# A hybrid attention layer: first loads in five pieces, and the keys' weights split ahead of the values'

### Which function is being tuned?

```python
def reference(x, g_mix, w_in, b_f, g_q, w_q_up, g_kv, w_kv_up, w_o,
              g_mlp, w_ff1, w_ff2, g_final):
    pos = jnp.arange(x.shape[1])
    for l in range(DEPTH):                      # DEPTH = 1, x is (1, 2048, 1024) float32
        h = _rmsnorm(x, g_mix[l])
        x = x + _hybrid_mixer(h, pos, w_in[l], b_f[l], g_q[l], w_q_up[l],
                              g_kv[l], w_kv_up[l], w_o[l])
        h2 = _rmsnorm(x, g_mlp[l])
        u = jnp.einsum('bsd,df->bsf', h2, w_ff1[l])
        x = x + jnp.einsum('bsf,fd->bsd', jnp.square(jax.nn.relu(u)), w_ff2[l])
    return _rmsnorm(x, g_final)

def _hybrid_mixer(h, pos, w_in, b_f, g_q, w_q_up, g_kv, w_kv_up, w_o):
    p = jnp.einsum('bsd,dc->bsc', h, w_in)      # the change acts on this product
    fq, fk, fv, f_logit, q_lat, kv_lat, k_rope_raw = jnp.split(p, IN_SPLITS, axis=-1)
...
```

### What was edited?

The first half-quarter of x, the query chunk 0 in three parts of 256 columns, and the other half-quarter come in five loads of 128 KB; each is split as it lands, and TensorE starts on a third of the chunk when it is there. For chunks 8 to 15 ScalarE and VectorE split the keys' columns first, TensorE waits for these alone (`wk_ready`), and for the values' ahead of the values' product. The variance of block 1 moves behind the last chunk, and the squares of the first x part behind chunk 1.

```diff
+    PIECES = 3
+    PIECE = W_Q // PIECES
@@ w_landed
-        return (wq_landed[i % Q_RAW], 16 * (i // Q_RAW + 1)) if i < KC else (...)
+        return (wq_landed[i % Q_RAW], 16 * (i // Q_RAW + (i % Q_RAW > 0))) if i < KC else (...)
@@ sync
+        def load_first_x(c):
+            sp.dma_start(x_sb[:, 0, c, :], io["x_own_t"][0, 0][:, c, :]).then_inc(first_x_landed[c], 16)
+
+        def load_first_w(j):
+            sp.dma_start(w_raw(0)[:, cols(j, PIECE)], io["w_q"][0][:, cols(j, PIECE)]).then_inc(first_w_landed[j], 16)
...
-        for i in range(2 * KC):
+        load_first_x(0)
+        for j in range(PIECES):
+            load_first_w(j)
+        load_first_x(1)
+        for i in range(1, 2 * KC):
@@ scalar, high_weight
-                nc.scalar.activation(wv[i - KC][0], w_raw(i)[:, W_KEYS:W_KV], ACT.Identity,
-                                     scale=gains[:, i - KC:i - KC + 1])
                 dst, width = wk_hi[:, i - KC, :], W_KEYS
             c = i % KC
             nc.scalar.activation(dst, w_raw(i)[:, 0:width], ACT.Identity, scale=gains[:, c:c + 1]
                                  ).then_inc(w_high, 1)
+            if i >= KC:
+                if i == 2 * KC - SHARED:
+                    act.wait_ge(q_chunk_done, KC)
+                nc.scalar.activation(wv[c][0], w_raw(i)[:, W_KEYS:W_KV], ACT.Identity, scale=gains[:, c:c + 1]
+                                     ).then_inc(wv_high, 1)
...
+        def first_high_x(c):
+            act.wait_ge(first_x_landed[c], 16)
+            nc.scalar.activation(act_hi[:, 0, c, :], x_sb[:, 0, c, :], ACT.Copy).then_inc(first_high, 1)
+
+        def first_high_w(j):
+            act.wait_ge(first_w_landed[j], 16)
+            nc.scalar.activation(wq[0][0][:, cols(j, PIECE)], w_raw(0)[:, cols(j, PIECE)], ACT.Identity,
+                                 scale=gains[:, 0:1]).then_inc(first_high, 1)
@@ scalar, the loop
+        first_high_x(0)
+        act.wait_ge(gains_landed, 16)
+        for j in range(PIECES):
+            first_high_w(j)
+        first_high_x(1)
+        for i in range(1, 2 * KC):
...
+            if i == 1:
+                nc.scalar.activation(square[:, 0], x_sb[:, 0, :, :], ACT.Square).then_inc(squared, 1)
@@ vector, low_weight
-                nc.vector.scalar_tensor_tensor(wv[c][1], w_raw(i)[:, W_KEYS:W_KV], gains[:, c:c + 1],
-                                               wv[c][0].bitcast(F32), ALU.mult, ALU.subtract)
-            nc.vector.scalar_tensor_tensor(lo, w_raw(i)[:, 0:width], gains[:, c:c + 1], hi.bitcast(F32),
-                                           ALU.mult, ALU.subtract).then_inc(w_ready, 1)
+            nc.vector.scalar_tensor_tensor(lo, w_raw(i)[:, 0:width], gains[:, c:c + 1], hi.bitcast(F32),
+                                           ALU.mult, ALU.subtract).then_inc(done, 1)
+            if i >= KC:
+                dve.wait_ge(wv_high, c + 1)
+                nc.vector.scalar_tensor_tensor(wv[c][1], w_raw(i)[:, W_KEYS:W_KV], gains[:, c:c + 1],
+                                               wv[c][0].bitcast(F32), ALU.mult, ALU.subtract).then_inc(w_ready, 1)
@@ vector, the loop
+        dve.wait_ge(first_high, 1)
+        first_low_x(0).then_inc(first_ready, 1)
+        for j in range(PIECES - 1):
+            first_low_w(j).then_inc(first_ready, 1)
+        first_low_w(PIECES - 1).then_inc(w_ready, 1)
+        dve.wait_ge(first_high, PIECES + 2)
+        first_low_x(1).then_inc(x_ready, 1)
+        for i in range(1, 2 * KC):
...
+            if i == 2 * KC - 1:
+                variance(("x", 1))
             if i in (KC + 3, KC + 5, 2 * KC - 1):
                 inverse(("x", 0), rstd[:, 0, :], ((i - KC - 3) // 2,))
-            if i == KC + 6:
-                variance(("x", 1))
@@ tensor
             for m in range(W_Q // P):
+                if c == 0 and m % 2 == 0:
+                    if m // 2 < PIECES - 1:
+                        pe.wait_ge(first_ready, 2 + m // 2)
+                    else:
+                        pe.wait_ge(w_ready, 1)
...
-            pe.wait_ge(w_ready, KC + c + 1)
+            pe.wait_ge(wk_ready, c + 1)
             pe.wait_ge(x_ready, QTR + c // XC + 1)
...
+            pe.wait_ge(w_ready, KC + c + 1)
             last = v_part(1, 0, c)
```

More of the change, by code:

```diff
@@ L198, in project @@
     trig_landed = [sem(f"trig_landed{i}") for i in range(2)]
+    first_x_landed = [sem(f"first_x_landed{i}") for i in range(XC)]
+    first_w_landed = [sem(f"first_w_landed{i}") for i in range(PIECES)]
+    first_high, first_ready = sem("first_high"), sem("first_ready")
     x_high, x_ready, squared, summed = sem("x_high"), sem("x_ready"), sem("squared"), sem("summed")
     w_high, w_ready = sem("w_high"), sem("w_ready")
+    wk_ready, wv_high = sem("wk_ready"), sem("wv_high")
     plain_done, plain_high = sem("plain_done"), sem("plain_high")
@@ L231, in w_landed @@
     def w_landed(i):
-        return (wq_landed[i % Q_RAW], 16 * (i // Q_RAW + 1)) if i < KC else (wkv_landed[(i - KC) % RAW], 16 * ((i - KC) // RAW + 1))
+        return (wq_landed[i % Q_RAW], 16 * (i // Q_RAW + (i % Q_RAW > 0))) if i < KC else (wkv_landed[(i - KC) % RAW], 16 * ((i - KC) // RAW + 1))
     def rope_raw(r):
@@ L385, in high @@
         def high(n, q):
-            act.wait_ge(x_landed[q], 16 * (n + 1))
+            act.wait_ge(x_landed[q], 16 * (n + (q > 0)))
             if n == 2:
@@ L399, in high_weight @@
             act.wait_ge(*w_landed(i))
-            if i == 0:
-                act.wait_ge(gains_landed, 16)
             if i < KC:
@@ L407, in high_weight @@
             else:
-                if i == 2 * KC - SHARED:
-                    act.wait_ge(q_chunk_done, KC)
-                nc.scalar.activation(wv[i - KC][0], w_raw(i)[:, W_KEYS:W_KV], ACT.Identity,
-                                     scale=gains[:, i - KC:i - KC + 1])
                 dst, width = wk_hi[:, i - KC, :], W_KEYS
@@ L512, in low @@
         def low(n, q):
-            dve.wait_ge(x_high, QTR * n + q + 1)
+            dve.wait_ge(x_high, QTR * n + q)
             hi = act_hi[:, n % 2, cols(q, XC), :].bitcast(F32)
@@ L518, in low_weight, with first_low_x, first_low_w @@
         def low_weight(i):
-            dve.wait_ge(w_high, i + 1)
+            dve.wait_ge(w_high, i)
             c = i % KC
             if i < KC:
-                hi, lo, width = wq[0][i % Q_SLOTS], wq[1][i % Q_SLOTS], W_Q
+                hi, lo, width, done = wq[0][i % Q_SLOTS], wq[1][i % Q_SLOTS], W_Q, w_ready
             else:
-                hi, lo, width = wk_hi[:, c, :], wk_lo[:, c, :], W_KEYS
-                nc.vector.scalar_tensor_tensor(wv[c][1], w_raw(i)[:, W_KEYS:W_KV], gains[:, c:c + 1],
-                                               wv[c][0].bitcast(F32), ALU.mult, ALU.subtract)
-            nc.vector.scalar_tensor_tensor(lo, w_raw(i)[:, 0:width], gains[:, c:c + 1], hi.bitcast(F32),
-                                           ALU.mult, ALU.subtract).then_inc(w_ready, 1)
+                hi, lo, width, done = wk_hi[:, c, :], wk_lo[:, c, :], W_KEYS, wk_ready
+            nc.vector.scalar_tensor_tensor(lo, w_raw(i)[:, 0:width], gains[:, c:c + 1], hi.bitcast(F32),
+                                           ALU.mult, ALU.subtract).then_inc(done, 1)
+            if i >= KC:
+                dve.wait_ge(wv_high, c + 1)
+                nc.vector.scalar_tensor_tensor(wv[c][1], w_raw(i)[:, W_KEYS:W_KV], gains[:, c:c + 1],
+                                               wv[c][0].bitcast(F32), ALU.mult, ALU.subtract).then_inc(w_ready, 1)
+        def first_low_x(c):
+            return nc.vector.tensor_tensor(act_lo[:, 0, c, :], x_sb[:, 0, c, :], act_hi[:, 0, c, :].bitcast(F32),
+                                           ALU.subtract)
+        def first_low_w(j):
+            dve.wait_ge(first_high, 2 + j)
+            piece = cols(j, PIECE)
+            return nc.vector.scalar_tensor_tensor(wq[1][0][:, piece], w_raw(0)[:, piece], gains[:, 0:1],
+                                                  wq[0][0][:, piece].bitcast(F32), ALU.mult, ALU.subtract)
         def variance(norm):
@@ L778, in _ @@
         for c in range(KC):
-            pe.wait_ge(w_ready, c + 1)
-            pe.wait_ge(x_ready, c // XC + 1)
+            if c > 0:
+                pe.wait_ge(w_ready, c + 1)
+                pe.wait_ge(x_ready, c // XC + 1)
             for m in range(W_Q // P):
+                if c == 0 and m % 2 == 0:
[3 more added lines that the diff above has]
+                        pe.wait_ge(w_ready, 1)
                 last = product(q_ps[m // 2][:, m % 2, :], [w[c % Q_SLOTS][:, cols(m, P)] for w in wq], acts(0, c),
```

### What does the profiler show before the change?

One profiled execution on the slowest core, in us unless ns is written; L12 is line 12 of the kernel. 1 busy time (PEld: TensorE's weight loads), 2 busy tenths in 40 slices (PEclk: granted clock), 3 DMA queues, 4 the chain that ended last, 5 costly groups with the idle time before them and its releaser, 6 DMA issues.

```text
span 681.4 us, 10906 instructions; the slowest of 8 cores (677.5 to 681.4 us)
## 1 busy us (share of the span) xinstructions
PE 657.3 (96%) x4230; PEld 575.0 (84%) x4230; DVE 493.0 (72%) x842; ACT 322.5 (47%) x509; POOL 94.6 (14%) x73
## 2 busy tenths in 40 slices
PE   4989999999999999999999999999989999999995
PEld 4988998989899898788888867668889999999993
DVE  5589979999897888767676587759666555555544
ACT  5664433743743474553433243433476444444443
POOL 2224312412323105320000011000000000000001
PEclk9999999999999999999999999999999999999998
DMA  8872523324313418664454041203547655666521
GB/s 219 231 236 75 147 67 94 99 76 147 98 63 98 148 26 170 166 136 96 99 117 99 1 154 63 63 0 94 185 142 231 216 186 186 186 189 188 186 87 62
DMA packets 66483, 87.25 MB, mean 128 GB/s; under 512 B 37368, under 2 KB 46392, under 8 KB 65784
## 3 DMA queue, kind: packets, MB, share of 16 engines
q1 hardware_dynamic: 66433, 86.57, 44.2%
HBM read 72.79 MB, written 13.80 MB: 127 GB/s over the span
## 4 chain that ended last, share of the span: by engine, by line
PE 88%; DVE 5%; DMA 3%; ACT 3%; issue 1%; SPq 1%; DVEq 0%; ACTq 0%
PE psum L245 30%; PE psum L1991 28%; PE psum L1653 5%; PE psum L1667 5%; PE psum L1374 4%; PE psum L1342 2%; PE psum L1344 2%; PE psum L1297 2%; DMA p_raw_rest<-w_kv 2%; PE psum L1289 2%; PE psum L1298 2%; PE psum L750 1%; PE psum L745 1%; DMA k_latt<-w_q 1%; PE psum L1348 1%
## 5 line engine op out<-in xcount | busy, mean ns | idle before, releaser
L245 PE MATMUL psum<-k_work_hi,p_wk_hi 128*128 128x256 f32 (+1 forms) x384 | 110.7, 288 | 2.4 <-DVE p_wk_lo L527 1.8
L245 PE MATMUL psum<-k_work_hi,p_wk_lo 128*128 128x256 f32 (+1 forms) x384 | 107.7, 280 | 0.0
L245 PE MATMUL psum<-k_work_lo,p_wk_hi 128*128 128x256 f32 (+1 forms) x384 | 107.6, 280 | 0.0
L1874 DVE TENSOR_TENSOR c_w_lo<-k_w_raw,c_w_hi 128x1024 fp32r<-128x1024 f32 x48 | 58.5, 1221 | 31.8 <-ACT c_w_hi L1792 31.8
L245 PEld LDWEIGHTS psum<-k_work_hi,p_wk_hi 128*128 128x128 f32 (+1 forms) x384 | 69.2, 180 | 4.5 <-DVE p_wk_lo L527 2.6
L245 PEld LDWEIGHTS psum<-k_work_lo,p_wk_hi 128*128 128x128 f32 (+1 forms) x384 | 69.3, 180 | 0.5
L245 PEld LDWEIGHTS psum<-k_work_hi,p_wk_lo 128*128 128x128 f32 (+1 forms) x384 | 69.3, 180 | 0.0
L245 PE MATMUL psum<-k_value_hi,k_work_hi 128*128 128x512 f32 x128 | 51.2, 400 | 0.0
L1991 PE MATMUL psum<-k_work_hi,c_w_hi 128*128 128x256 f32 x176 | 49.4, 281 | 1.5 <-ACT c_relu L1804 1.0
L245 PE MATMUL psum<-k_value_hi,k_work_lo 128*128 128x512 f32 x128 | 50.6, 396 | 0.0
L1792 ACT ACTIVATE c_w_hi<-k_w_raw 128x1024 fp32r<-128x1024 f32 x48 | 49.1, 1046 | 2.6 <-DMA k_w_raw<-w_ff 1.5
(11 more groups left out here) (266 smaller groups left out, 1880.2 us busy)
## 6 DMA issues: line engine op xcount, KB each, us to landing
k_w_raw<-w_ff SPq DMA_DIRECT2D x64, 512.0 KB, 4.8
k_work_raw<-x_t SPq DMA_DIRECT2D x32, 256.0 KB, 3.5
feat<-k_latt SPq DMA_DIRECT2D x32, 256.0 KB, 2.8
v_dram<-p_raw_rest SPq DMA_DIRECT2D x16, 256.0 KB, 3.3
k_w_raw<-w_o SPq DMA_DIRECT2D x8, 512.0 KB, 5.2
p_raw_rest<-w_kv SPq DMA_DIRECT2D x5, 612.0 KB, 6.6
p_raw_rest<-w_q SPq DMA_DIRECT2D x6, 384.0 KB, 6.5
p_wk_hi<-feat SPq DMA_DIRECT2D x4, 512.0 KB
```

What stands on the lines that cost most here:

```text
L245: op = nc.tensor.matmul(out, w[i], a[j], start=start and k == 0, stop=stop and k == 2, skip_group_check=shared)
L1874: nc.vector.tensor_tensor(w_lo[i % RING], raw[:, i % RAW, :], w_hi[i % RING].bitcast(F32), ALU.subtract).then_inc(w_ready, 1)
```

### What were the times without the change?

| | before |
|---|---|
| median of 3 runs | 681.84 us |
| the profiled execution | 683.21 us, its span 681.4 us on the slowest core |
| PE busy | 657.3 us, 96% of the span |
| DVE busy | 493.0 us, 72% |
| ACT busy | 322.5 us, 47% |
| PE's share of the chain that ended last | 88% |
| in the first 10 us: PE busy, DMA share | 0.00 us, 0.74 |
| PE's granted clock in 10 to 64 us | 1.00 of full |

### What did the forecast say?

TensorE was taken to bound the kernel as a whole, but to be fed late in the first 62 us. The terms 1.8 + 1.2 - 0.4 = 2.6 us took 681.84 to 679.2 us, range 677.0 to 681.0.

### What happened to the run time?

The edit hardly moved the run time (+0.33%).

The change made the kernel slower: 1.0033 of the time before, with a 95% interval of 1.0022 to 1.0044. The mean is 684.02 us against 681.77 us for the kernel before, 2.2 us more. Beside the experiments the kernel before ran 48 more times, with a mean of 681.85 us and a mean span of 678.59 us over all their cores; these two are what the experiments are compared with. (On all 8 cores some executions show one die at a lower clock throughout; every mean and ratio here leaves them out.)

A forecast was written before the change was run, and what follows sets the result against it.

The forecast's parts named there:

- costs 0.4 us: End of the first stage: the variance moved behind the last chunk lengthens DVE's chain, a loss of 0.4 us.
- The first product: Kernel start: TensorE's first product comes near 6.3 us instead of 10.06 us, 3.8 us there but not at the end.
- What is kept is what passes into the reuse of buffers: Weight loads into recycled slots: the wait for TensorE goes, splits follow landings about 2 us earlier; 1.8 us gained.
- the load that the forecast had put about 2 us earlier: Load at 21.97 us, which waited for query chunk 6's split: held by the landing instead, about 2 us earlier.
- Keys ahead of the values: Weight splits: chunks complete about 0.6 us sooner after landing, counted twice along recycled slots to the last load: 1.2 us.
- The way to the other side: First stage: later weight loads and the variance's place end it some 1 us later, 682.9 us; chance of slower 0.04.

### Why was the prediction wrong?

The forecast was 0.4% faster; the kernel became 0.33% slower.

**The main cause is the variance of block 1, moved behind the last chunk.** With that alone put back the kernel took 681.71 us in the mean instead of 684.02 us, level with the 681.85 us of the kernel before. The forecast had this step, as "costs 0.4 us", and this step failed. As an instruction it does cost that (0.33 us). What was missed is what waits for it. ScalarE takes its square root ahead of block 2's splits and squares, and GpSimd's sums wait for the squares. With the variance put back the first of these sums lies beside VectorE's reciprocal, which takes 1.75 us either way, and the later ones slow two steps behind it (1.37 and 1.57 us from start to next start, 0.33 and 0.46 in the changed kernel). In the changed kernel all of them come behind the reciprocal. They slow the multiplication ahead of these two steps (1.43 us instead of 0.46), both reductions and the low split (1.21, 1.32 and 1.10 us instead of 0.65, 0.22 and 0.61). Together with the variance itself that made VectorE's work from the last chunk's split to the latents' read 11.08 us long instead of 9.90: 0.33 us the variance, and 0.85 us, by subtraction, the worse collision.

That TensorE would wait longer there was foreseen; that the wait has a price of its own was not. In some cores TensorE's granted clock fell behind it (0.72 in 62 to 68 us on the slowest core), and 96 matmuls took 13.13 us instead of 11.60. The mean granted clock was 0.994 or less in 14 of 40 cores, in 7 of 72 with the variance put back, and in none of 384 before. With the small loads about one core in ten reads so even where that wait is short (9 of 80 with these loads alone, their spans no longer than the others'); the rest came with the longer wait. As the slowest of eight cores makes the time, such a fall is paid almost every time: in all 5 executions of the changed kernel the slowest core was one with a low clock, in 2 of 9 with the variance put back. Eight more matmuls in the idle stretch took 1.3 us off the time, with the later start unchanged.

**The first product** was put at 6.3 us; it came at 5.99 us in the mean, 3.6 us earlier. Right, and rightly held to be worth little by itself.

**"What is kept is what passes into the reuse of buffers", 1.8 us.** This step failed, in sign. The wait for TensorE went, as said, but the loads behind it came later, not earlier: the first of keys and values was issued at 18.05 us against 17.42 us in the mean of the cores, and the load that the forecast had put about 2 us earlier went from 21.97 to 22.51 us on its core. The forecast gave the later issues and smaller packets only to the other side. With the small loads alone the kernel took 682.68 us against 681.85 us. From 2 to 8 us the transfers moved 1.06 MB a core with them, and 1.22 to 1.31 MB in the three kernels with whole loads. That shortfall of 0.16 to 0.25 MB is 0.7 to 1.1 us at the 235 GB/s that the small loads' kernel moved in 6 to 8 us, an estimate. With the keys split first and the variance at its old place, whole loads instead of the small ones made the loads of keys and values begin 1.0 us earlier (17.16 us against 18.14) and the time 0.7 us less (681.00 against 681.71 us), with intervals that overlap.

**Keys ahead of the values, 1.2 us.** The direction was right and the size too large. Alone it gave 681.18 us, 0.7 us less than before in time and 0.5 us in the cores' mean. The forecast counted 0.6 us for each of two generations of a buffer; why less arrived stays open. So does what joins the two parts: in the cores' mean, keys first and the small loads together took 0.15 us less than before, while the two alone add up to 0.4 us more.

**The core that was read.** The forecast rested on the slowest core of one execution. Its last chunk was complete at 52.02 us where the mean of the eight was 49.85; it had more to gain than the others. That core did gain: block 2 began 1.36 us earlier in it. The mean of the eight went from 59.79 to 60.01 us.

**The way to the other side** named both losses, small loads and the variance's place, at 682.9 us, and the forecast gave slower a chance of 0.04. Both were there, the first load of keys and values came about 1 us later than with whole loads, and the variance cost more than keys first gave (2.3 us against 0.7). The chance was far too small, and the clock was not among the losses.

The Trainium skill bears on two of these. "GPSIMD Engine Reference", section Key points, says that GpSimd shares its SBUF interfaces with VectorE and contends with VectorE's instructions that have two SBUF inputs or run in a two-port mode. By that the reductions, which have two inputs, should suffer beside GpSimd, and the trace agrees: 1.27 and 1.40 us on one core beside its sums, 0.29 us clear of them. "TensorE: Matmul & The Clock Gate", Part 1, says that the throttled state is the default and that activity releases it. The trace agrees in so far as the clock fell to the lower level behind an idle stretch, 2.04 us long on the slowest core; on another core a longer one had no such fall behind it.

### What carries over to other kernels?

Before an instruction moves back on one engine, list what waits for it on the others, and what those then run beside: here a 0.4 us operation held up a square root, four splits and squares and the sums behind them, and moving it cost 2.3 us. Where TensorE is already the slowest, a longer single wait can cost more than its length, as here the clock fell behind it in some cores, and the slowest core makes the time. Read stage times as the mean of the cores: here the slowest core of one execution overstated what the stage could give. Here starting TensorE sooner did not pay, as the loads behind did not come sooner: cutting the first loads into small ones fed TensorE 3.6 us earlier and began the loads of keys and values about 1 us later.

### What did the runs show of the hardware?

- Two long steps from one matmul's start to the next were followed by a lower clock: 2.43 us in the changed kernel (granted 0.72 in 62 to 68 us), and 2.58 us when ScalarE's square root was moved behind two splits of block 2 (0.83 in 60 to 70 us). Both times 96 matmuls took 1.5 us more. On other cores of the same two executions 3.10 and 2.55 us were not followed by one. Whether the clock falls can't be told from the length of the wait alone.
- The first matmuls, of 256 columns, started 0.21 us apart and later ones 0.12 us apart, while the granted clock read 1.00 in both. The faster pace came at 14.7 us in the mean before and at 14.4 us after the change (11.6 to 16.2 us, core by core), though the first product came 3.6 us earlier; so the earlier matmuls ran mostly at the slower pace.
- Several operations of VectorE beside GpSimd's sums took up to four times as long: 1.27 us for a scale and add of 128x256 that takes 0.28 us alone. A reciprocal of 128x256 took 1.75 us with a sum beside it and without.
- Loads of 128 KB, issued every 0.46 us, kept the 16 DMA engines busy for 0.69 to 0.72 of 4 to 6 us in the mean of the cores; loads of 256 and 384 KB for 0.96 to 0.97.
